# Turning the experts' hidden activations on VectorE, with the expert blocks written out as one sequence

### What is the reference?

```python
def swiglu(x, w_gate, w_up, w_down):
    return (jax.nn.silu(x @ w_gate) * (x @ w_up)) @ w_down

def moe_swiglu(x, w_router, w_gate, w_up, w_down):
    logits = (x @ w_router).astype(jnp.float32)
    top_vals, top_idx = lax.top_k(logits, TOP_K)          # TOP_K = 2 of N_EXPERTS = 8
    weights = jax.nn.softmax(top_vals, axis=-1)
    combine = jnp.sum(jax.nn.one_hot(top_idx, N_EXPERTS, dtype=jnp.float32) * weights[..., None], axis=-2)
    out = jnp.zeros_like(x)
    for e in range(N_EXPERTS):
        out = out + combine[..., e:e + 1] * swiglu(x, w_gate[e], w_up[e], w_down[e])
    return out
```

### What was edited?

VectorE turns the hidden activations by 16 transposes of 32x96 per block, straight from SBUF to SBUF, in squares of 32x32; TensorE's three transposes and ScalarE's copy are gone. The loop over experts on all engines, the loading queue included, becomes a written-out sequence of 56 blocks, and TensorE does the down products of block b-1 behind the gate and up products of block b across the experts' borders too. The gate and up products read the tokens from `xt`, and the copy to `xe` is gone. The scatter of an expert moves behind the second gate and up products of the next one, `sel_t` gets two buffers, and the first expert scatters nothing.

```diff
-    xe, nxt = at("xe", [P, KD, CAP], F32, nxt)
     y_fold, nxt = at("y_fold", [P, W // 2], F32, nxt)
     sel, nxt = at("sel", [P, T, CAP], F32, nxt)
-    sel_t, nxt = at("sel_t", [P, S], F32R, nxt)
+    sel_t, nxt = at("sel_t", [P, 2, S], F32R, nxt)
...
-    m_bt, m_nxt = at("m_bt", [P, 2, 3, P], F32, m_nxt)
+    m_bt, m_nxt = at("m_bt", [P, 2, 4, 3, G3], F32, m_nxt)
...
-    def gu_at(j):
-        return G_BLK * j - 2 if j else 0
-
-    def down_at(j):
-        return G_BLK * j + 8 if j < NJ - 1 else G_EXP - 2
+    NB = NE * NJ
+    N_RING = NE * G_EXP
+
+    def gu_at(b):
+        return G_BLK * b - 2 if b else 0
+
+    def down_at(b):
+        return G_BLK * b + 8 if b < NB - 1 else N_RING - 2
...
+            for b in range(NB):
+                e, j = divmod(b, NJ)
+                act.wait_ge(s0["used"], used0 + (G_MOE + gu_at(b) + 4))
+                nc.scalar.activation(m_sg[:, 0:2 * P].rearrange("p (q n) -> p q n", n=P),
+                                     ps[0][:, :].rearrange("p (q x) -> p q x", x=2 * P)[:, :, 0:P],
+                                     ACT.Silu).then_inc(e_silu, 1)
+                nc.scalar.activation(m_sg[:, 2 * P:NQ], ps[1][:, 0:P], ACT.Silu).then_inc(e_silu, 1)
+                if j == 0 and e:
+                    unfold(used0 + (G_MOE + down_at(b - 1) + 2), y_hi, y_folded, fold0 + 3 * e)
+                if j == 1:
+                    act.wait_ge(st_full, full0 + (e + 1))
+                    nc.scalar.copy(sel_t[0:CAP, e % 2, :], ps[3][0:CAP, 0:S]).then_inc(st_copied, 1)
...
+            def hidden(b):
+                if r is not None or b:
+                    dve.wait_ge(bt_ready, hid0 + b)
+                dve.wait_ge(e_silu, silu0 + (2 * b + 1))
+                nc.vector.tensor_tensor(m_hb[:, 0:2 * P].rearrange("p (q n) -> p q n", n=P),
+                                        ps[0][:, :].rearrange("p (q x) -> p q x", x=2 * P)[:, :, P:2 * P],
+                                        m_sg[:, 0:2 * P].rearrange("p (q n) -> p q n", n=P), ALU.mult)
+                dve.wait_ge(e_silu, silu0 + (2 * b + 2))
+                nc.vector.tensor_tensor(m_hb[:, 2 * P:NQ], ps[1][:, P:2 * P], m_sg[:, 2 * P:NQ], ALU.mult)\
+                    .then_inc(e_hid, 1)
+
+            def turn_hidden(b):
+                dve.wait_ge(e_hid, hid0 + (b + 1))
+                for q in range(4):
+                    blocks = m_hb[q * G3:(q + 1) * G3, :].rearrange("p (c s n) -> p c s n", s=4, n=G3)
+                    for s in range(4):
+                        last = nc.vector.transpose(m_bt[s * G3:(s + 1) * G3, b % 2, q, :, :], blocks[:, :, s, :])
+                last.then_inc(bt_ready, 1)
+
+            for b in range(NB):
+                e, j = divmod(b, NJ)
+                hidden(b)
+                if j == 1 and e:
+                    add_scattered(sc0 + 2 * T * (e - 1))
+                    dve.wait_ge(sc_added, sc0 + 2 * T * e)
+                    weights(e)
+                turn_hidden(b)
+                if j == 0:
+                    if r is not None or e:
+                        dve.wait_ge(st_full, full0 + e)
+                    select(slice(e, e + 1) if r is None else bass.ds(dve.snap(r * NE + e), 1))
+                    if e:
+                        unfold(y_hi, y0 + (2 * e - 1), y_lo)
...
+            def gate_up(b):
+                for half in range(2):
+                    slot = landed(gu_at(b) + 2 * half)
+                    assert landed(gu_at(b) + 2 * half + 1) == slot + 1
+                    for c in range(4):
+                        k = 4 * half + c
                         for t, q, n in PIECES:
                             grp, n0 = (t, q) if t < 3 else (q, 3)
+                            tok = b // NJ * CAP + grp * G3
+                            o = ps[q // 2][t * G3:(t + 1) * G3, q % 2 * 2 * P:(q % 2 + n) * 2 * P]
+                            both = ring[:, slot:slot + 2, c, n0 * P:(n0 + n) * P]
+                            last = mm(o.rearrange("p (q x n) -> p q x n", q=n, x=2), xt[:, k, tok:tok + G3],
+                                      both.rearrange("p x (q n) -> p q x n", q=n), k == 0 and q != 1,
+                                      k == KD - 1 and (n == 2 or q != 0))
+                    last.then_inc(s0["used"], 2)
+
...
+            def down(b):
+                pe.wait_ge(bt_ready, hid0 + (b + 1))
+                for i in range(2):
+                    slot = landed(down_at(b) + i)
...
+                            grp, n0 = (t, q) if t < 3 else (q, 3)
+                            tok = m_bt[:, b % 2, grp, c, :] if c < 3 else m_bt[:, b % 2, 3, grp, :]
                             last = mm(ps[2 + q // 2][t * G3:(t + 1) * G3, q % 2 * 2 * P:(q % 2 + n) * 2 * P], tok,
                                       ring[:, slot, 2 * kk + n0 // 2, n0 % 2 * 2 * P:(n0 % 2 + n) * 2 * P],
...
+                                      b % NJ == 0 and c == 0 and q != 1,
+                                      b % NJ == NJ - 1 and c == 3 and (n == 2 or q != 0))
                     last.then_inc(s0["used"], 1)
...
+            def select_turn(e):
+                pe.wait_ge(sel_ready, sel0 + (e + 1))
+                if r is not None or e:
+                    pe.wait_ge(y_lo, y0 + 2 * e)
+                for m in range(T):
+                    last = nc.tensor.transpose(ps[3][0:CAP, m * P:(m + 1) * P], sel[:, m, :], ident[:, :])
+                last.then_inc(st_full, 1)
+
+            for b in range(NB + 1):
+                e, j = divmod(b, NJ)
+                if b < NB:
+                    if b == 0:
+                        pe.wait_ge(gx_act, gx0 + KD // 2)
+                        pe.wait_ge(gx_dve, gx0 + KD // 2)
+                    else:
+                        pe.wait_ge(e_hid, hid0 + b)
+                    if b == 1:
+                        pe.wait_ge(gx_act, gx0 + KD)
+                        pe.wait_ge(gx_dve, gx0 + KD)
+                    gate_up(b)
                    if j == 1:
...
+                        select_turn(e)
+                        if e:
+                            if r is not None or e > 1:
+                                pe.wait_ge(sc_added, sc0 + 2 * T * (e - 1))
+                            scatter(y0 + 2 * (e - 1), e - 1)
+                        pe.wait_ge(st_copied, sel0 + (e + 1))
+                if b:
+                    down(b - 1)
```

More of the change, by code:

```diff
@@ L68, in build_trunk @@
     G_EXP = G_BLK * NJ
-    CYC = G_EXP // RING
+    CYC = NE * G_EXP // RING
     ROUNDS = -(-S // CAP)
@@ L77, in build_trunk @@
     LAST_BANKS = (4, 5, 0, 1)
-    SC_BANK = (5, 6, 7, 3)
+    SC_BANK = (4, 5, 6, 7)
     PIECES = ((0, 0, 2), (1, 0, 2), (2, 0, 2), (3, 0, 1), (3, 1, 1), (0, 2, 1), (1, 2, 1), (2, 2, 1), (3, 2, 1))
@@ L306, in build_trunk @@
     gx_dve = sem("gx_dve")
-    xe_ready = sem("xe_ready")
     ring_landed = [sem(f"ring_landed{i}") for i in range(RING)]
-    h_turned = sem("h_turned")
     bt_ready = sem("bt_ready")
@@ L420, in _ @@
         load(rows(ple_w_proj[1], 0), True)
[L422 to L430, removed]
-                for k in range(2):
-                    if idx == down_at(j) + k:
-                        return rows(of(moe_w_down, ex), j * W + k * 2 * P), True
@@ L435, in ring_load @@
[L435 to L446, removed]
+        def ring_load(n):
+            slot, landed = RING_SLOT[n % RING], ring_landed[n % RING]
+            for b in range(max(0, n // G_BLK - 1), min(NB, n // G_BLK + 2)):
+                e, j = divmod(b, NJ)
+                for k in range(4):
+                    if n == gu_at(b) + k:
+                        w = (moe_w_gate, moe_w_up)[k % 2]
+                        sp.dma_start(ring[:, slot], cols(w[0, e], j * W, k // 2)).then_inc(landed, 16)
+                for k in range(2):
+                    if n == down_at(b) + k:
+                        sp.dma_start(flat(ring[:, slot]), rows(moe_w_down[0, e], j * W + k * 2 * P))\
+                            .then_inc(landed, 16)
@@ L447, in _ @@
+        for n in range(N_RING):
+            if n < RAW:
+                sp.wait_ge(streams[0]["lo"], G_MOE - RAW + 1 + n)
+            elif n < RING - 2:
+                sp.wait_ge(streams[0]["used"], G_MOE - (1 if n < RING - 4 else 0))
+            elif n < RING:
                 sp.wait_ge(gx_full, 2 * KD)
             else:
[L449 to L460, removed]
@@ L462, in _ @@
-        ring_loads(1, NE, 0)
+                sp.wait_ge(streams[0]["used"], G_MOE + n - RING + 1)
+            ring_load(n)
         sp.wait_ge(route_ready, 1)
@@ L465, in _ @@
             for r in range(1, ROUNDS):
-                sp.wait_ge(gx_full, (r + 1) * (2 * KD))
-                ring_loads(r * NE, (r + 1) * NE, r * NE)
+                for n in range(N_RING):
+                    if n == RING - 2:
+                        sp.wait_ge(gx_full, (r + 1) * (2 * KD))
+                    sp.wait_ge(streams[0]["used"], G_MOE + r * N_RING + n - RING + 1)
+                    ring_load(n)
```

(124 more changed lines are left out.)

### What did one profiled run look like?

The page is one execution under the profiler, slowest core; times in us unless marked ns, Lnnn a source line. Parts: engine busy times, 40 slices in busy tenths (PEclk is TensorE's granted clock), DMA queues, the critical chain, the costliest instruction groups (busy, mean ns, idle before and its releaser), DMA issues.

```text
span 1655.4 us, 34464 instructions
## 1 busy us (share of the span) xinstructions
PE 1557.2 (94%) x15287; PEld 1104.8 (67%) x15287; DVE 487.5 (29%) x732; ACT 387.5 (23%) x573; POOL 40.9 (2%) x46
## 2 busy tenths in 40 slices
PE   8999999999899979989989989989989989989997
PEld 6887788887688866656656656656656655655655
DVE  5776555557745571001001001001001001001017
ACT  4433533443445431010010010010010010010022
POOL 2011000000000010000000000000000000000020
PEclk9999999999999989999999999989999999999998
DMA  9774555463453149998998998998998997997940
GB/s 377 268 266 146 184 180 199 154 220 134 159 202 105 58 173 366 395 359 326 389 355 330 389 351 330 386 354 318 394 358 301 386 381 280 381 398 271 393 166 26
DMA packets 193927, 463.86 MB, mean 280 GB/s; under 512 B 7425, under 2 KB 7441, under 8 KB 193265
## 3 DMA queue, kind: packets, MB, share of 16 engines
q1 hardware_dynamic: 191392, 450.92, 73.3%
q0 software_dynamic: 2384, 10.60, 1.7%
HBM read 460.44 MB, written 1.05 MB: 279 GB/s over the span
## 4 chain that ended last, share of the span: by engine, by line
PE 91%; DVE 4%; issue 3%; ACT 1%; POOL 0%; POOLq 0%; DVEq 0%; ACTq 0%
PE ps L1401 87%; PE ps L1845 2%; PE ps L1418 1%; DVE acc L924 1%; DVE htl L896 1%; DVE stats L933 0%; PE ps L1729 0%; PE ps L1750 0%; PE ps L1621 0%; DVE h L929 0%; DVE split L881 0%; ACT hth L598 0%; ACT split L583 0%; DVE acc L1339 0%; DVE eqk L1279 0%
## 5 line engine op out<-in xcount | busy, mean ns | idle before, releaser
L1401 PE MATMUL ps<-ring,xe 128*32 128x256 f32 (+1 forms) x8064 | 611.8, 460 | 46.5 <-issue 46.5
L1401 PEld LDWEIGHTS ps<-ring,xe 128*32 128x32 f32 x8064 | 380.3, 112 | 267.5 <-issue 72.5
L1401 PE MATMUL ps<-split,hth 128*128 128x512 f32 x1216 | 385.7, 399 | 8.7 <-DVE htl L896 4.5
L1401 PE MATMUL ps<-ring,m_bt 128*32 128x256 f32 (+1 forms) x4032 | 311.1, 451 | 0.0
L1401 PEld LDWEIGHTS ps<-split,hth 128*128 128x128 f32 x1216 | 231.7, 192 | 57.8 <-DVE htl L896 7.8
L1353 DVE TENSOR_TENSOR m_hb<-ps,m_sg 128x256 f32<-128x256 f32 x56 | 23.8, 425 | 822.6 <-ACT m_sg L832 822.6
L1401 PEld LDWEIGHTS ps<-ring,m_bt 128*32 128x32 f32 x4032 | 185.2, 110 | 99.8 <-issue 8.2
L1401 PE MATMUL ps<-split,htl 128*128 128x512 f32 x608 | 240.2, 395 | 0.0
L832 ACT ACTIVATE m_sg<-ps 128x256 f32<-128x256 f32 x56 | 21.5, 384 | 704.6 <-PE ps L1401 704.6
L881 DVE TENSOR_TENSOR split<-raw,split 128x2048 fp32r<-128x2048 f32 x50 | 114.1, 2291 | 82.9 <-ACT split L583 82.8
L1401 PEld LDWEIGHTS ps<-split,htl 128*128 128x128 f32 x608 | 116.8, 192 | 25.1
(11 more groups left out here) (222 smaller groups left out, 817.2 us busy)
## 6 DMA issues: line engine op xcount, KB each, us to landing
ring<-in_moe_w_gate_dram SPq DMA_DIRECT2D x112, 1024.0 KB, 6.7
ring<-in_moe_w_up_dram SPq DMA_DIRECT2D x112, 1024.0 KB, 8.3
ring<-in_moe_w_down_dram SPq DMA_DIRECT2D x112, 1024.0 KB, 7.7
raw<-in_gm_w_in_dram SPq DMA_DIRECT2D x14, 1024.0 KB, 12.2
raw<-in_ffn_w_gate_dram SPq DMA_DIRECT2D x14, 1024.0 KB, 5.0
raw<-in_ffn_w_up_dram SPq DMA_DIRECT2D x14, 1024.0 KB, 6.1
raw<-in_ffn_w_down_dram SPq DMA_DIRECT2D x14, 1024.0 KB, 4.9
raw<-in_fox_w_in_dram SPq DMA_DIRECT2D x12, 1024.0 KB, 5.2
```

What stands on the lines that cost most here:

```text
L1401: return nc.tensor.matmul(o, a, b, start=start, stop=stop)
```

### How long did it take before?

| | |
|---|---|
| median of 3 runs | 1654.6 us (1653.86 to 1657.77) |
| profiled execution, its own time | 1657.42 us |
| its span | 1655.4 us |
| PE busy | 1557.2 us (94%) |
| DVE busy | 487.5 us (29%) |
| ACT busy | 387.5 us (23%) |
| expert weights | 112 loads each of gate, up and down, 1024 KB each |
| HBM traffic over the span | 279 GB/s |

### What was expected?

The prediction took TensorE to bound the experts' stage that bounds the kernel. Savings of 71 us (loop), 27 (transposes) and 2 (empty scatter), less 8 for new waits, made 92 us and a forecast of 1562 us, between 1548 and 1585.

### Did it help?

The edit saved 6.0% of the run time.

The kernel after takes 1556.2 us (median) against 1654.2 us before: a ratio of 0.9395, 95% interval 0.9371 to 0.942, or 98 us less by the medians and 100 by the ratio (96 to 104 by its interval).

The account below looks back on a forecast made before the run.

Parts of the forecast that it names:

- What bounds the stage: Experts' stage: TensorE is the limit, 15.68 us of matmuls and 0.48 us of transposes per block, pausing only between experts, 5.63 us.
- The size of a turn: TensorE's loop between two experts: a 5.63 us gap and about 4.5 us lost behind it, seven times, 71 us saved.
- slow restart: First gate and up products behind each gap: 14.96 us at a lowered clock instead of 10.45, about 4.5 us lost.
- The transposes: Three transposes per block leave TensorE: 56 x 0.48 = 27 us saved.
- VectorE's side: VectorE's 16 turns of 32 x 96 per block: at most 4.5 us, covered by TensorE's other products except in the last block.
- The give-back: New waits for the selection's copy may cost 1 us per expert, 8 us in the sum.
- The weights: Weight loads must reach 401 GB/s; the queue showed 400 when pressed, and 14 full slots cover a small deficit.
- The feared way to a slower end: Written-out code or late weights pause TensorE every block: 56 pauses of 10.1 us, ending near 2120 us; slower given 0.03.
- the first expert's scatter of zeros: The first expert's empty scatter, four pairs of matmuls on TensorE, is dropped: 2 us saved.

### Why the time was right and three of its terms were not

**What bounds the stage.** The prediction took TensorE for the limit, block after block, with one unexplained gap of 5.63 us between two experts. That held: written out, TensorE runs 200 us on end without a pause. The main cause of the 98 us is the turn of TensorE's loop over the experts. With that loop alone written out in the old kernel, and transposes, order and all other engines' loops as they were, the kernel took 1589.0 us, 66 us less than the 1655.0 beside it. With two experts in each turn of the loop it took 1617.3 us: four of seven turns gone, 38 us less, 9.4 us for each, the same price as 66 / 7 = 9.4. In that run the borders without a jump had no pause, though their register arithmetic and their order were unchanged.

**The size of a turn.** Predicted were 5.63 us of gap and about 4.5 us of slow restart, 7 x 10.1 = 71 us; measured were 66. Both parts were seen. The granted clock averaged 0.59 from 1112 to 1120 us, a window that begins 0.9 us behind the restart and not around it, between the levels 0.5 (1.2 GHz) and 1.0 (2.4 GHz), and the first gate and up products of an expert took 14.96 us; without the gap before them they took 10.50 us at a clock of 1.00. What the engine did before the clock fell was to stand idle: the clock was 1.00 as this gap began and 0.50 in its last two us.

This step was 5 us too dear, for the most part because one border stood for seven. In the old trace the seven gaps are 5.07 to 5.63 us long, 36.5 us together, so the one read was the longest. The gate and up products behind them take 2.5 to 6.1 us more than 10.50, 30.6 us together. Nor is all of that the clock: 10.0 of the 30.6 us are a second pause after the first 11 matmuls, which the prediction had counted as slow restart. The last border of the old kernel shows it:

```profile
1483.47 5.07 issue
1488.54 2.78 PE ps L1401 x11
1491.32 2.15 issue
```

What fills the gap is not shown outright. In the old trace the DMA view from 1105 to 1108 us, which holds the first 2.5 us of a gap, has, for packets, MB and share, the queue of the weights and that of the instructions:

```profile
q1 hardware_dynamic: 590, 1.18, 101.8%
q8 instruction: 2, 0.03, 6.1%
```

So 0.03 MB of code moved just there, with the data queue full, against the same two packets in a whole 20 us inside an expert (1080 to 1100 us). The other six gaps of that trace hold two such packets each as well, but with two experts in each turn of the loop the three gaps hold only one each. A fetch of the loop's first instructions is a likely reading, not a shown one. The Trainium skill, "Runtime: NRT & Kernel Launch", section "Instruction fetch mechanics", says that fetching ahead is sequential, and that a taken branch to a target outside the current window has to wait for a fetch by DMA; the trace agrees in that packets of code stand behind each jump and that code written out showed no gap. How long the fetch itself takes, and whether the full data queue lengthens it, was not tried.

**The transposes.** Predicted was 56 x 0.48 = 27 us, from the time that the chain of waits gave to the three transposes. This step missed in size: the blocks became shorter by 0.61 us, 34 us in all, and with TensorE's transposes put back into the new kernel it took 1591.8 us, 36.8 us more. In each block the chain had booked 0.13 us of the three transposes' price on the matmuls around them. Moved alone, into the old kernel, the turn gave only 21 us: TensorE waited 0.5 us for it at the end of every expert, and an expert became 2.9 us shorter (from 125.0 to 122.1 us, a seventh of the time from the first to the last expert's select turn) instead of 7 x 0.61 = 4.3. The 0.9 us that this leaves open lie across the borders, and their cause was not traced: from an expert's last product to the next one's select turn the old trace has anything from 33.6 to 37.2 us.

**VectorE's side.** An upper bound of 4.5 us per block was estimated from a product of 0.28 us; 16 turns of 270 ns take 4.3 us, and the trace has them in 4.5. Only at the end of the last block TensorE stood still for it, 0.6 us, as foreseen. The Trainium skill, "VectorE: DVE Perf Modes", section "The three transpose paths", says that VectorE transposes only in blocks of 32x32; the kernel issues 16 instructions, each of three such squares, one for each pair of a group of 32 partitions read and one written. Their 4.5 us are seven times the 0.6 us that TensorE's transposes cost a block, and still free but for that last wait, since TensorE had other products to work on.

**The give-back.** About 1 us per expert, 8 us, was set aside for new waits on the selection's copy. This step missed: TensorE's waits in the stage show

```profile
PE ps L1397 <- DVE m_hb L1337: 1.1, 1, 1.1
...
PE ps L1397 <- DVE m_bt L1345: 0.6, 1, 0.6
PE ps L1397 <- ACT sel_t L822: 0.5, 1, 0.5
```

one wait for the copy, 0.5 us, with the first expert, which has no scatter to cover it. The 1.1 us are the first expert's too, whose second gate and up products have no earlier down products in front of them. The order across the borders is what keeps the list so short: with each expert ended by its own down products the new kernel took 1571.3 us, 16 us more.

**The weights.** The prediction put the need at 401 GB/s and trusted a ring of 14 slots. At 15.54 us per block it is 6 x 1.05 MB / 15.54 us = 405 GB/s within an expert. The queue gave it: 397 GB/s over 200 us, experts' borders included, and 410 in the best slices of 39 us. TensorE has no wait for a landing in the stage; it is the queue that waited for TensorE to free slots, 738 us in all between 600 and 1530 us:

```profile
SPq L430 <- PE ps L1397: 506.3, 159, 29.1
SPq L433 <- PE ps L1397: 231.7, 56, 4.3
```

The feared way to a slower end, a pause in every block of written-out code, did not occur.

**The sum.** Predicted 71 + 27 + 2 - 8 = 92 and 1562 us. Measured by themselves, the loop's turn (66) and the transposes (34 by the spacing of the blocks, 37 with them put back) make 100 to 103, against 98 to 100 for the whole change, whose interval reaches from 96 to 104. So the transposes were taken 7 us too low and the give-back 7 us too high, and the loop 5 us too high; the 2 us of the first expert's scatter of zeros, which is dropped, are too small to be told from the spread of the runs. The terms that missed pulled both ways, so that 1562 came within 6 us of 1556.2 is in part luck.

### What carries over to other kernels?

Where TensorE is the limit, look in the chain of waits for idle time at a loop's turn that no engine releases: with 46.5 us over seven turns it cost 6.6 us of idle time each here, the lower clock behind it brought that to 9.4, and writing the loop out gave 66 us. Price an operation that is to leave TensorE by the spacing of the blocks around it, not by its own rows: 0.61 us here where its rows said 0.48. A slower engine may take such an operation over for nothing if a later stage of work lies between, but at every border where that stage ends the cover has to be kept: without it the kernel took 16 us more here, 4.0 of them in waits for the turn itself and 8.4 in waits for the multiplication ahead of it.

### What did the runs show of the hardware?

Two things were not expected. The loop's turn has a second pause: after 11 matmuls the chain stops once more, for 1.2 to 2.4 us with two experts in each turn of the loop and for 0.7 to 2.5 us at the seven borders of the kernel before. With it the price of a turn is far from even: gap and slow restart came to between 7.6 and 11.2 us within one execution. And the 400 GB/s read before was no limit of the weight queue: the old kernel's own trace has 407 GB/s from 1070 to 1077 us, and the new one 407 from 1105 to 1112 us and 410 in slices of 39 us. Since the queue waited for TensorE, its limit is still not known.
